# Final RMSNorm of a hybrid decoder layer in two halves of columns

### Which function is being tuned?

```python
def rmsnorm(x, w):
    xf = x.astype(jnp.float32)
    y = xf * lax.rsqrt(jnp.mean(xf * xf, axis=-1, keepdims=True) + EPS)
    return (y * w.astype(jnp.float32)).astype(x.dtype)

def ffn(h, lp):
    return (jax.nn.silu(h @ lp['w_gate']) * (h @ lp['w_up'])) @ lp['w_down']
...
    x = x + ffn(rmsnorm(x, lp['norm_ffn']), lp)
...
    y_prompt = rmsnorm(xp, norm_final)
    y_sample = rmsnorm(xs, norm_final)
```

### What was edited?

The squares of columns 0 to 1023 of the eight prompt tiles are summed by ScalarE when step `m` = 35 has been added, and those columns are multiplied by the norm's weight by GpSimd. The sum, divided by D and with EPS added, is the bias of the later root, so the late square covers columns 1024 to 2047 only. ScalarE then multiplies columns 0 to 1023 by the reciprocal root, VectorE scales columns 1024 to 2047. VectorE's order is new: the scaling of tile p-1 stands between the two adds of tile p. Each prompt tile is stored in two halves. The sample rows are squared and scaled at full width.

```diff
--- before.py
+++ after.py
@@ -1524,17 +1524,35 @@
                         k += 1
                 n += 1
 
+    def act_fin_early():
+        for t in range(8):
+            act.wait_ge(*at('dve.x3', 35, t))
+            if t >= 1:
+                act.wait_ge(*last('act'))
+            act.activation(out=jk[:, 0:1024], in_=resid[:, t, 0:1024], func=AF.Square,
+                           accum_out=nsq[:, t:t + 1]).then_inc(*sig('act.std', 'fsq', t))
+        act.wait_ge(*last('act'))
+        act.activation(out=nsq[:, 0:8], in_=nsq[:, 0:8], func=AF.Identity, scale=1.0 / D,
+                       bias=eps_t).then_inc(*sig('act.step'))
+
     def act_final():
+        act_fin_early()
         for p, t in enumerate(TF):
             rows = trows(t)
+            c0 = 0 if t == 8 else 1024
             act.wait_ge(*(at('dve.x5', 3) if t == 8 else at('dve.x4', t, 1)))
             if p >= 4:
                 act.wait_ge(*at('dve.yt', p - 4))
-            act.activation(out=jk[0:rows], in_=resid[0:rows, t, :], func=AF.Square,
+            act.activation(out=jk[0:rows, c0:D], in_=resid[0:rows, t, c0:D], func=AF.Square,
                            accum_out=nst[0:rows, p % 4:p % 4 + 1]).then_inc(*sig('act.step'))
             act.wait_ge(*last('act'))
             act.activation(out=nst[0:rows, 4 + p % 4:5 + p % 4], in_=nst[0:rows, p % 4:p % 4 + 1], func=AF.Sqrt, scale=1.0 / D,
-                           bias=eps_t[0:rows]).then_inc(*sig('act.std', 'fin', p))
+                           bias=eps_t[0:rows] if t == 8 else nsq[:, t:t + 1]).then_inc(*sig('act.std', 'fin', p))
+            if t < 8:
+                act.wait_ge(*at('pool.rstd', 'nf', t))
+                act.wait_ge(*at('dve.rstd', 'fin', p))
+                act.activation(out=resid[:, t, 0:1024], in_=resid[:, t, 0:1024], func=AF.Copy,
+                               scale=nst[:, 8 + p % 4:9 + p % 4]).then_inc(*sig('act.xn', 'fin', p))
 
     def act_program():
         act_front()
@@ -2074,36 +2092,43 @@
                 m += 1
 
     def dve_final():
-        def add(t):
-            for q in range(2):
-                r2 = resid[0:128, t, 1024 + q * 512:1536 + q * 512]
-                dve.wait_ge(*at('pe.fl', t, q))
-                tt(r2, r2, bank(B.of[('fl', t, q)]), ALU.add, 'dve.x4', t, q)
+        def add(t, q):
+            r2 = resid[0:128, t, 1024 + q * 512:1536 + q * 512]
+            dve.wait_ge(*at('pe.fl', t, q))
+            tt(r2, r2, bank(B.of[('fl', t, q)]), ALU.add, 'dve.x4', t, q)
+
+        def out(p):
+            t = TF[p]
+            rows = trows(t)
+            c0 = 0 if t == 8 else 1024
+            if p >= 4:
+                dve.wait_ge(*at('act.xn', 'fin', p - 4 if p > 5 or p == 4 else p - 3))
+            dve_rstd('fin', p)
+            if p == 0:
+                dve.wait_ge(*at('nfb'))
+            vchain()
+            r = resid[0:rows, t, c0:D]
+            dve.scalar_tensor_tensor(out=r, in0=r, scalar=nst[0:rows, 8 + p % 4:9 + p % 4], in1=nfb[0:rows, c0:D],
+                                     op0=ALU.mult, op1=ALU.mult).then_inc(*sig('dve.yt', p))
 
         for q in range(2):
             d2 = dsT[:, 8 + 4 * q:12 + 4 * q, :].rearrange("p c t -> p (c t)")
             dve.wait_ge(*at('pe.fl', 8, q))
             tt(d2, d2, bank(B.of[('fl', 8, q)])[:, 0:4 * TS], ALU.add, 'dve.x4', 8, q)
-        for p in range(10):
-            if p < 9:
-                t = TF[p]
-                if t == 8:
-                    for j in range(4):
-                        r2 = resid[0:TS, 8, j * 512:(j + 1) * 512]
-                        dve.wait_ge(*at('pe.ft', j))
-                        tt(r2, r2, bank(B.of[('ft', j)])[0:TS], ALU.add, 'dve.x5', j)
-                else:
-                    add(t)
-            if p == 1:
-                dve.wait_ge(*at('nfb'))
-            if p >= 1:
-                t = TF[p - 1]
-                rows = trows(t)
-                r = resid[0:rows, t, :]
-                dve_rstd('fin', p - 1)
-                vchain()
-                dve.scalar_tensor_tensor(out=r, in0=r, scalar=nst[0:rows, 8 + (p - 1) % 4:9 + (p - 1) % 4], in1=nfb[0:rows],
-                                         op0=ALU.mult, op1=ALU.mult).then_inc(*sig('dve.yt', p - 1))
+        for p, t in enumerate(TF):
+            if t == 8:
+                for j in range(4):
+                    r2 = resid[0:TS, 8, j * 512:(j + 1) * 512]
+                    dve.wait_ge(*at('pe.ft', j))
+                    tt(r2, r2, bank(B.of[('ft', j)])[0:TS], ALU.add, 'dve.x5', j)
+                    if j == 0:
+                        out(p - 1)
+            else:
+                add(t, 0)
+                if p >= 1:
+                    out(p - 1)
+                add(t, 1)
+        out(8)
 
     def dve_program():
         dve_front()
@@ -2397,6 +2422,10 @@
         for cb in range(2, 8):
             d0 = 36 * D + cb * 8 * 256
             pool.dma_start(out=wdl[:, cb - 2], in_=w_down[:, d0:d0 + 2048].rearrange("p (f n) -> p f n", n=256)).then_inc(*sig('wl%d' % min(cb - 2, 2), cb, by=16))
+        pool.wait_ge(*at('nfb'))
+        for t in range(8):
+            pool.wait_ge(*at('act.std', 'fsq', t))
+            ptt(resid[:, t, 0:1024], resid[:, t, 0:1024], nfb[:, 0:1024], ALU.mult, 'pool.rstd', 'nf', t)
 
 
 
@@ -2464,8 +2493,14 @@
         sp.dma_start(out=nfb, in_=nfin.partition_broadcast(128)).then_inc(*sig('nfb', by=16))
         for p, t in enumerate(TF):
             rows = trows(t)
+            if t < 8:
+                sp.wait_ge(*at('act.xn', 'fin', p))
+                sp.dma_start(out=y[t * 128:(t + 1) * 128, 0:1024], in_=resid[:, t, 0:1024]).then_inc(*sig('yo', t, 0, by=16))
+                sp.wait_ge(*at('dve.yt', p))
+                sp.dma_start(out=y[t * 128:(t + 1) * 128, 1024:D], in_=resid[:, t, 1024:D]).then_inc(*sig('yo', t, 1, by=16))
+                continue
             sp.wait_ge(*at('dve.yt', p))
-            sp.dma_start(out=y[t * 128:(t + 1) * 128, :] if t < 8 else ys, in_=resid[0:rows, t, :]).then_inc(*sig('yo', t, by=16))
+            sp.dma_start(out=ys, in_=resid[0:rows, 8, :]).then_inc(*sig('yo', t, by=16))
         for name in ('scv', 'ocv', 'kvout', 'kvold', 'ossm', 'hs0', 'hs1', 'hs2', 'hs3', 'mko0', 'mko1', 'yo'):
             sp.wait_ge(*E.total(name))
```

### What does the profiler show before the change?

One profiled execution on the slowest core, in us unless ns is written; L12 is line 12 of the kernel. 1 busy time (PEld: TensorE's weight loads), 2 busy tenths in 40 slices (PEclk: granted clock), 3 DMA queues, 4 the chain that ended last, 5 costly groups with the idle time before them and its releaser, 6 DMA issues.

```text
span 1887.8 us, 34253 instructions; the slowest of 8 cores (1877.8 to 1887.8 us)
## 1 busy us (share of the span) xinstructions
PE 1738.2 (92%) x12886; PEld 990.3 (52%) x12886; DVE 746.9 (40%) x1433; ACT 537.6 (28%) x852; POOL 375.6 (20%) x590
## 2 busy tenths in 40 slices
PE   2888889989999999778999999999999999999997
PEld 1445554434444445434445964469546854684473
DVE  2677675539883233285111321123112411241137
ACT  5677453247872065235000001000010000000104
POOL 0211121038882000232020211102010201020100
PEclk9999899999997999878999999999999999999998
DMA  9751354042347874884251635517350744272444
GB/s 223 139 153 41 46 83 76 11 89 90 102 116 141 183 152 90 128 133 76 45 89 30 113 62 79 84 20 115 55 98 10 121 71 69 36 122 45 68 90 190
DMA packets 70495, 173.97 MB, mean 92 GB/s; under 512 B 8480, under 2 KB 17440, under 8 KB 66720
## 3 DMA queue, kind: packets, MB, share of 16 engines
q0 software_dynamic: 53696, 111.24, 38.1%
q1 hardware_dynamic: 15776, 60.40, 10.2%
q10 hardware_dynamic: 864, 0.15, 0.0%
HBM read 263.58 MB, written 21.42 MB: 151 GB/s over the span
## 4 chain that ended last, share of the span: by engine, by line
PE 78%; DVE 8%; issue 5%; DMA 4%; ACT 4%; POOL 0%; DVEq 0%; SPq 0%; ACTq 0%; POOLq 0%
PE ps L499 66%; PE ps L646 3%; PE ps L658 2%; DMA xine<-xpv 2%; DVE cacc L1631 1%; PE ps L514 1%; DMA wblk<-cmk 1%; DVE rden L2011 1%; ACT xn L1130 1%; DVE ymix L1869 1%; DMA xin<-xo 1%; DVE yA L1561 1%; PE ps L724 1%; PE ps L727 1%; ACT cacc L1165 1%
## 5 line engine op out<-in xcount | busy, mean ns | idle before, releaser
L499 PE MATMUL ps<-mixT,wg 128*128 128x512 bf16 (+1 forms) x2112 | 346.0, 317 | 1.4 <-DVE mixT L1561 1.4
L499 PE MATMUL ps<-mixT,wu 128*128 128x512 bf16 (+1 forms) x2112 | 346.0, 317 | 0.0
L1522 ACT ACTIVATE sg<-ps 128x512 f32<-128x512 f32 x132 | 62.5, 474 | 858.4 <-PE ps L499 854.8
L1561 DVE TENSOR_TENSOR aT<-sg,ps 128x512 bf16<-128x512 f32 x132 | 70.2, 532 | 565.4 <-PE ps L499 564.9
L499 PE MATMUL ps<-wd,aT 128*128 128x256 bf16 x2432 | 272.7, 274 | 6.9 <-DVE aT L1561 3.5
L499 PEld LDWEIGHTS ps<-wd,aT 128*128 128x128 bf16 x2432 | 236.5, 98 | 35.4 <-issue 7.7
L499 PEld LDWEIGHTS ps<-mixT,wg 128*128 128x128 bf16 x2112 | 161.2, 98 | 167.8 <-issue 1.9
L499 PEld LDWEIGHTS ps<-mixT,wu 128*128 128x128 bf16 x2112 | 161.3, 98 | 166.1
L1561 DVE TENSOR_TENSOR resid<-resid,ps 128x256 f32<-128x256 f32 (+1 forms) x344 | 157.4, 464 | 179.4 <-PE ps L499 176.8
L499 PE MATMUL ps<-wblk,mixT 128*128 128x512 bf16 (+1 forms) x576 | 126.8, 380 | 0.0
L2321 POOL DMA_DIRECT2D wg<-w_gate x88 | 47.0, 557 | 368.5 <-PE ps L499 340.7
(11 more groups left out here) (326 smaller groups left out, 1971.8 us busy)
## 6 DMA issues: line engine op xcount, KB each, us to landing
wg<-w_gate POOLq DMA_DIRECT2D x88, 256.0 KB, 8.2
wu<-w_up POOLq DMA_DIRECT2D x88, 256.0 KB, 11.2
wd<-w_down POOLq DMA_DIRECT2D x50, 320.0 KB, 6.6
xin<-xo SPq DMA_DIRECT2D x8, 1024.0 KB, 6.0
h0f<-sssm SPq DMA_DIRECT2D x16, 512.0 KB, 4.4
s_ssm<-h0f SPq DMA_DIRECT2D x16, 512.0 KB, 4.9
wblk<-w_out POOLq DMA_DIRECT2D x16, 512.0 KB, 14.1
xin<-xo SPq DMA_DIRECT2D x32, 256.0 KB, 10.6
```

The costliest lines, as they stand in the source:

```text
L499: i = pe.matmul(out, lhsT=lhs[k], rhs=rhs[k], start=(k == 0), stop=(k == n - 1))
L1522: act.activation(out=sg[k % 2][:, 0:gsz], in_=bank(B.of[('fg', n, c2, gi)])[:, 0:gsz], func=AF.Silu).then_inc(*sig('act.sg', n, c2, gi))
L1561: dve.tensor_tensor(out=out, in0=in0, in1=in1, op=op).then_inc(*sig(*(mark or ('dve.step',))))
```

### How fast was the old version?

| | |
|---|---|
| runs of before, median of 2 | 1978.95 us (1888.08 to 2069.82) |
| profiled execution | 1888.84 us, span of the slowest core 1887.8 us (cores 1877.8 to 1887.8) |
| TensorE busy | 1738.2 us, 92% of the span |
| VectorE busy | 746.9 us, 40% |
| ScalarE busy | 537.6 us, 28% |
| GpSimd busy | 375.6 us, 20% |
| last matmul ends | 1873.65 us |
| last scaling ends | 1883.80 us |

### Faster or slower?

New time over old: 1.0039, so close to no change.

The changed kernel took 1897.75 us (median of 16 runs), the kernel before 1888.11 us (median of 15). In some runs of both, cores of one die (0 to 3 or 4 to 7) show a lower granted clock and take longer, and the ratio is taken from the other runs: 1.0039, 95% interval 1.0028 to 1.0049, about 7.4 us slower, where 3.4 us were forecast.

What follows compares the result with a forecast made beforehand. VectorE's loop over ScalarE was to bound the end: from 1860.7, six tiles of 3.83 lead to 1883.7, 2.07 + 1.2 to 1887.0, then a 3.5 us store; span 1890.5 to 1891.5. Predicted 1891.5 us, range 1883 to 1898.

Steps and rivals of the forecast that it cites:

- VectorE and not TensorE sets the pace at the end: Behind the last down projection: VectorE's 3.72 us a row tile sets the pace, against TensorE's 3.48, done at 1873.65.
- The closed loop over ScalarE: Per prompt tile at the end: way 2.07, scaling 1.2, add 0.64, less 0.08 overlap: 3.83 us, no better than 3.72.
- The late start: Sample tile and tile 1: full-width way and scaling stand before tile 1's adds, which end at 1860.7 instead of 1856.2.
- GpSimd's products beside VectorE: Eight products, 1.9 us each at best, end around 1853 to 1859, early enough; may cost the first scalings a microsecond.
- The end: Last store, behind the last scaling: half as large, takes 3.5 us, below the full one's 3.9.
- The way to the other side: If the way over ScalarE hides behind TensorE, the end is TensorE-bound: span 1881.5, time 1882.5 us.

### Why was the prediction wrong in its size?

The main cause of the slowdown is the place of VectorE's scaling between the two adds of the next tile. It leaves one add of 0.64 us to cover the 2.06 us from a tile's last add, over ScalarE's square and root, to its scaling, so VectorE stands idle in every tile. With only this order undone in the changed kernel the last scaling ended 9.8 us earlier on six of the eight cores and 8.1 on two (30.5 or 32.1 in place of 40.2 us after the start of TensorE's last block of 112 matmuls; 34.5 in the kernel before). With only this order put into the kernel before, it ended 19.0 us later. The traces show the change 6.8 us slower from that start to the core's end. With GpSimd's products left out, 3.7 of these remained; the other 3.1 are the products' delay of one scaling (2.0) and a later end behind the last scaling (1.1), whose cause is open.

Point by point:

- That VectorE and not TensorE sets the pace at the end held: TensorE's last block took 24.34 us in both kernels, and no wait of it shows in the changed one.
- The closed loop over ScalarE was forecast as 2.07 us of way (from a tile's last add to the start of its scaling), 1.2 of scaling and 0.64 of add, less 0.08 of overlap, 3.83 us a tile; its mechanism held. Measured: 2.06, 1.20 (1.28 less 0.08 of overlap) and 0.68, 3.94 us. The overlap had been taken off a scaling already rounded down to 1.2. Over six tiles the 0.11 us above the forecast are 0.6 to 0.7 us.
- The late start was forecast as 4.5 us (the adds of tile 1 end at 1860.7 in place of 1856.2, on the clock of the kernel before), since the sample tile's full-width square and scaling stand in the same loop. The square of tile 1 began 13.51 us after the start of the block, against 6.99 before, 6.5 us later. The 2.0 us above the forecast are the next point.
- The step that failed: GpSimd's products beside VectorE were mis-sized. The prediction let them cost the first scalings a microsecond, outside the sum's main terms, and priced a product at 1.9 us at best, where one took 2.35. The first scaling was put at 1.2 us and took 3.32 to 3.35 us, some 2.05 us more than the 1.28 that the same operation took without the products. Everything behind it moved by that much, as the loop has no slack: without the products the last scaling ended at 38.2 instead of 40.2 us, against 37.7 forecast. This is the largest term of the miss on VectorE's path.
- What holds VectorE up fits a rule of the Trainium skill, in "SBUF — State Buffer", section "Who interferes with whom": a VectorE instruction with two inputs in SBUF contends with a GpSimd instruction that reads SBUF, and one with at most one such input, outside the two-port modes, doesn't. The trace agrees: the scaling (two inputs in SBUF) went from 1.28 to 3.35 us beside a product, while the adds with one input in PSUM took 0.42 us at 256 columns while products ran, as in the kernel before.
- The end was mis-sized too: 3.5 us from the last scaling to the end were forecast for a half-size store, and 4.4 to 5.6 (median 5.1) were measured, where the kernel before took 4.0. Half the bytes landed hardly sooner: a core's median is 3.3 to 4.0 us for half stores and 3.9 for whole ones, and the last two half stores took 3.7 to 4.4. The last half is also issued 0.35 us after the scaling (core 5), as SyncE is still issuing the one before. The Trainium skill, in "DMA: Bandwidth & Descriptors", section "Anatomy of one DMA — SWDGE (gpsimd) path", has a fixed part of about 2 us in each transfer beside the part that grows with the bytes; that halving took 0.6 us of 3.9 at most is in line with a large fixed part, though these stores are issued by SyncE. With whole stores in the changed kernel the end still came 4.5 to 5.0 us (median 4.8) behind the last scaling: of the 1.1 us more than before, 0.3 go with the halves, and the other 0.8 us is open (below).

Together: 2.5 us at the last scaling (40.2 against 37.7) and 1.6 us at the end (5.1 against 3.5), 4.1 us on top of a forecast of about 2.7 from the block's start on, gives the 6.8 us read from the traces. The direction and the main mechanism were right, and the forecast size was less than half of the measured one.

The way to the other side, an end bound by TensorE at 1882.5 us, would have needed the way over ScalarE hidden. With both adds of a tile put first again in the changed kernel it was nearly hidden (0.19 us of waiting in most tiles, 2.9 us in all), and the last scaling came 4.0 us earlier than before on six cores. Yet three of that kernel's ten runs took 1883.4 to 1887.9 us and the others 1908 or more, against 1883.8 to 1887.1 us in ten of 19 runs of the kernel before. Tiles came every 2.93 us, the DMA engines were 92.8% busy over the last 16 us where they had been 72.1%, and the core ended 5.4 to 7.1 us after the last scaling in place of 4.0.

### What carries over to other kernels?

When an engine's work is halved, write down the loop, not the load: from its last instruction on a tile, over the other engine and back, to the next one that depends on it. The work put between the two ends of that way must be at least as long as the way (2.06 us here against 0.64), and a software pipeline that holds is worth more than an instruction cut in half. Before putting products on GpSimd, look what VectorE reads meanwhile, and before speeding up the producer of stores, look at how busy the DMA engines already are.

### What did the runs show of the hardware?

- A 128x1024 scaling of VectorE with two SBUF inputs took 3.32 to 3.35 us beside GpSimd's products and 1.28 us without. The products took 2.35 us each, one 3.34 us. With the adds first, on two of the eight cores, the scaling took 5.65 and 5.67 us, and there none of the products took over 2.39 us: VectorE lost 4.4 us, nearly two products, and GpSimd nothing.
- 512 KB in rows of 4 KB landed in 3.3 to 4.0 us (medians of the eight cores of the changed kernel), 1 MB in rows of 8 KB in 3.9 us. At 358 GB/s of stores asked for, half stores landed in 5.2 us.
- In the kernels that keep GpSimd's products, whole stores or half, the queue q14 fetched instructions once in the last 8 us on every core, and the core ended 0.4 to 1.5 us (1.4 to 3.1 with the adds first) later behind the last scaling than the 4.0 of before. With whole stores and the products the last store took 4.4 to 4.8 us on every core, where the median was 3.9 or 4.0. The kernel before, the one with the new order alone and the one without products had no such fetch. But without the products three cores with half stores still needed 4.7 to 5.2 us. So whether the fetch is the cause wasn't settled.

This is the page's row of queues in the changed kernel, core 5, 1903 to 1919 us:

```profile
q1 hardware_dynamic: 1154, 4.19, 69.1%
q14 instruction: 1, 0.01, 0.1%
```
